# Reordering ScalarE, VectorE and TensorE around the query projections of a two-layer hybrid trunk

**Profiler page.** How to read it: one execution, slowest core, us unless ns; L and a number is a source line. 1 busy time by engine, 2 the same in 40 slices (tenths; PEclk the granted TensorE clock), 3 DMA queues, 4 the chain that set the end, 5 groups by cost and what they waited for, 6 DMA issues and landing times.

```text
span 552.1 us, 9060 instructions; the slowest of 8 cores (544.5 to 552.1 us)
## 1 busy us (share of the span) xinstructions
PE 499.8 (91%) x3558; PEld 414.4 (75%) x3558; DVE 332.2 (60%) x722; ACT 206.5 (37%) x474; POOL 41.4 (7%) x35
## 2 busy tenths in 40 slices
PE   2589979789988899989999999978999999999994
PEld 2356669567455555547989999978997899998993
DVE  0312398888686702874776546544542778986665
ACT  2425374662221435322142222111153653344544
POOL 0403333600000000000000000000000100020000
PEclk9589998899979999989999999999997999999998
DMA  8999900000743999999999999999999499999601
GB/s 239 335 341 316 337 8 0 1 0 2 229 144 126 308 333 336 341 327 327 340 332 338 341 330 337 339 338 342 341 326 340 157 321 331 342 350 327 242 1 39
DMA packets 21354, 140.84 MB, mean 255 GB/s; under 512 B 2368, under 2 KB 2496, under 8 KB 12224
## 3 DMA queue, kind: packets, MB, share of 16 engines
q1 hardware_dynamic: 21312, 140.27, 75.5%
HBM read 139.73 MB, written 0.52 MB: 254 GB/s over the span
## 4 chain that ended last, share of the span: by engine, by line
PE 56%; DMA 11%; DVE 7%; ACT 2%; issue 1%; SPq 0%; DVEq 0%; ACTq 0%
PE ps L1553 27%; DMA ada<-adr_dram 8%; PE ps L1562 7%; PE ps L1576 5%; PE ps L1484 3%; DMA slot<-ffn_dram 3%; DVE ada L797 2%; PE ps L1207 2%; PE ps L1328 2%; PE ps L1339 1%; PE ps L1622 1%; PE ps L1446 1%; DVE h L1061 1%; DVE mx L935 1%; PE ps L1478 1%
## 5 line engine op out<-in xcount | busy, mean ns | idle before, releaser
L1553 PE MATMUL ps<-h,slot 128*128 128x147 f32 (+1 forms) x1344 | 167.4, 281 | 5.9 <-DMA slot<-ffn_dram 4.6
L1553 PEld LDWEIGHTS ps<-h,slot 128*128 128x128 f32 x1344 | 164.1, 190 | 8.9 <-DMA slot<-ffn_dram 5.2
L797 DVE SCALAR_TENSOR_TENSOR ada<-ada,crow 128x1024 f32<-128x1024 f32 x60 | 72.2, 1221 | 30.8 <-DMA ada<-adr_dram 30.6
L733 ACT ACTIVATE cu<-ps,cst 128x145 f32<-128x145 f32 (+1 forms) x88 | 39.7, 462 | 99.9 <-PE ps L1553 97.9
L1084 DVE SCALAR_TENSOR_TENSOR cv<-ps,cst,cu 128x145 f32<-128x145 f32 (+1 forms) x88 | 31.5, 358 | 59.2 <-ACT cu L733 59.2
L1562 PE MATMUL ps<-gt,slot 128*128 128x145 f32 x352 | 47.3, 288 | 1.0 <-DVE gt L1103 0.8
L1562 PEld LDWEIGHTS ps<-gt,slot 128*128 128x128 f32 x352 | 44.8, 190 | 1.8 <-DVE gt L1103 1.4
L935 DVE TENSOR_REDUCE mx<-ps 128x1 f32<-128x512 f32 (+3 forms) x60 | 32.1, 591 | 11.5 <-PE ps L1328 11.5
L707 ACT ACTIVATE pr<-ps 128x588 f32<-128x588 f32 x40 | 24.4, 658 | 36.2 <-PE ps L1435 36.2
L739 ACT ACTIVATE sg<-cv 128x145 f32<-128x145 f32 (+1 forms) x44 | 14.0, 318 | 56.6 <-DVE cv L1085 56.6
L1085 DVE SCALAR_TENSOR_TENSOR cv<-ps,cst,cv 128x145 f32<-128x145 f32 (+1 forms) x88 | 31.7, 361 | 3.1
(11 more groups left out here) (212 smaller groups left out, 741.0 us busy)
## 6 DMA issues: line engine op xcount, KB each, us to landing
slot<-ffn_dram SPq DMA_DIRECT2D x44, 1536.0 KB, 19.7
ada<-adr_dram SPq DMA_DIRECT2D x60, 512.0 KB, 14.1
eu<-ade_dram SPq DMA_DIRECT2D x8, 1024.0 KB, 21.1
lu<-ade_dram SPq DMA_DIRECT2D x6, 1024.0 KB, 6.4
xb<-xk_dram SPq DMA_DIRECT2D x5, 1024.0 KB, 23.4
wq<-wq_dram SPq DMA_DIRECT2D x4, 1024.0 KB, 14.5
wo<-wo_dram SPq DMA_DIRECT2D x2, 2048.0 KB, 22.5
lp<-adr_dram SPq DMA_DIRECT2D x8, 512.0 KB, 8.4
```

The source lines that it names most:

```text
L733: act.activation(cu[g % 2][z][:, 0:w - 2], ps[:, 2 * (g % 2) + z, 1:w - 1], ACT.Identity, bias=cst[:, cw(l, 3, z) + i:cw(l, 3, z) + i + 1] ...
L797: dve.scalar_tensor_tensor(w[:, :], w[:, :], 1.0, crow[:, :], ALU.mult, ALU.mult, accum_out=macc[:, f:f + 1]).then_inc(ada_dve, 1)
L1553: mm = pe.matmul(ps[:, 2 * (g % 2) + z, 0:w], slot[g % NS][:, c:c + P], h[:, k, a:b], start=k == 0, stop=k == FT - 1)
```

**Old kernel.**

| | us |
|---|---|
| median of 3 runs | 553.89 (553.11 to 554.38) |
| the profiled execution, its own time | 553.92 |
| span of its slowest core (core 5) | 552.1 |
| spans of the cores | 544.5 to 552.1 |
| TensorE busy on core 5 | 499.8 (91%) |
| VectorE busy | 332.2 (60%) |
| ScalarE busy | 206.5 (37%) |
| GpSimd busy | 41.4 (7%) |

**Reference program.**

```python
def attention_mixer(hx, hc, wqkv, q_gain, k_gain, wo, need_ctx):   # 16 heads, 4 key heads, 64 wide
    # hx (1024 tokens), hc (256 context tokens): modulate(rmsnorm(x, norm_w), shift, scale)
    qx, kx, vx = project(hx)            # q = rmsnorm(q, q_gain), k = rmsnorm(k, k_gain), per head
    qc, kc, vc = project(hc)
    qx, kx = rope_2d(qx, tables), rope_2d(kx, tables)
    k_all, v_all = concatenate([kc, kx]), concatenate([vc, vx])
    ox = softmax(qx @ k_all.T * 64 ** -0.5) @ v_all, then @ wo     # per head
```

**Change tried.** On ScalarE the squares of block 2 move from ahead of the modulation of the own tokens to behind it, the modulation moves behind the squares of key tiles 0 and 1, and the 1/rms of blocks 2 and 3 and the copy of query block 3 change places. On VectorE tile 2 is taken after the key tables and the first rotation. On TensorE the own tokens' sum stands inside tile 2, and the sums of the context, the transposes of tiles 0 to 3 and the last head sums change places within tiles 4 and 5.

```diff
@@ ScalarE
             x_rstd(1)
             own_rstd()
-            x_squares(2)
...
-            own_modulated(0, FT // 2)
             k_squares(0)
-            own_modulated(FT // 2, FT)
             k_squares(1)
             k_rstd(0)
-            x_rstd(2)
+            own_modulated(0, FT)
+            x_squares(2)
             k_squares(2)
             k_squares(3)
             k_rstd(1)
             x_high(2)
             copied(0)
+            x_rstd(2)
             rstd_of(0)
             x_squares(3)
             copied(1)
             rstd_of(1)
             copied(2)
+            x_rstd(3)
             q_high(0)
             rstd_of(2)
-            x_rstd(3)
+            copied(3)
             x_squares(CB)
-            copied(3)
             rstd_of(3)
             x_rstd(CB)
             x_high(3)
@@ VectorE
             taken(1)
             own_scale()
-            taken(2)
             tables_gained()
             k_rope(0)
+            taken(2)
             taken(3)
@@ TensorE
             x_sums(1)
-            kv_tile(2)
-            x_sums(OB)
+            woven(2, [(2, [(x_sums, OB)])])
             kv_tile(3)
             project(0)
...
-            woven(4, [(2, [(head_sums, 3)]), (4, [(x_sums, CB), (key_turned, 0)]), (6, [(key_turned, 1)])])
-            woven(5, [(4, [(key_turned, 2)]), (6, [(key_turned, 3)])])
+            woven(4, [(2, [(key_turned, 0)]), (6, [(head_sums, 3)])])
+            woven(5, [(2, [(x_sums, CB)]), (4, [(key_turned, 1)]), (6, [(key_turned, 2)]), (8, [(key_turned, 3)])])
```

**Effect.** The kernel now needs 1.1% less time.

The changed kernel takes 548.09 us at the median, against 554.13 us for the kernel before in the same comparison: a ratio of 0.9891, with a 95% interval of 0.987 to 0.9911, so 6.0 us faster. In the experiments one die or both often ran at a lower granted clock, so their times are told as the mean span of the cores whose granted clock was above 0.95, beside the kernel before on the same chip, and as stage times from such cores. The changed kernel itself was not timed on those chips; what an experiment gives or takes against it is read from the stage times.

The account below looks back on a forecast made before the run. TensorE, starved by ScalarE in the query projections, was taken as the bound. 11 us saved ahead of the maxima, about 6 us given back: 553.9 - 5.0 = 548.9 us, between 545.5 and 552.3 us.

Parts of the forecast that it names:

- The first wait and the slow matmuls behind it: Query projections: squares of query block 0 some 5 us earlier, saving 4.0 us of TensorE waiting and 2.2 us of slow matmuls.
- The second wait: TensorE's later wait for query squares in the projections: 2.9 us goes, with a slow stretch of perhaps 2 us.
- The own sum pays for the reordering: Own tokens' sums go from 65.35 to about 61.2 us, paying for the reordering; first projection still starts at 71.07 us.
- The key tables, moved ahead of GpSimd's additions: On VectorE, the tables moved into its pause ahead of those additions take 1.5 to 2 us instead of 4.40.
- What is given back: Up to the maxima: about 6 us lost to a 2 us block 3 wait and a chain shortening by only some 5.5 us.
- What is left reaches the end: Behind the maxima: the chain ahead of the weight transfers moves with TensorE, so 5.0 us reaches the end, 548.9 us.
- That all 11 us and more would be given back: Rival: new waits for GpSimd's sums and first maxima, with slow matmuls, give 555.5 us; slower had chance 0.08.
- That one misplaced pair of instructions was the matter: Experiment's rival: moving only query block 0's squares and copy on ScalarE gains about 5 us, 548.5 or less; no chance given.

**Why the prediction was right, and where it was not.**

The forecast was 548.9 us, 5.0 us faster; the kernel takes 548.09 us, 6.0 us faster, with an interval that reaches from 4.9 to 7.2 us. Waits, clocks and matmul times below are those of the slowest core of each kernel, where nothing else is said. The main cause is the one that was forecast. TensorE had starved in the query projections because ScalarE and VectorE came late with work around the keys. With the own tokens' sum 4.1 us earlier and the orders that build on it, TensorE's 6.9 us of waits for the squares of query blocks are gone, its matmuls there run at the full granted clock (1.00 instead of 0.87), and the stage from the first projection to tile 4 falls from 25.1 to 20.3 us. What is left of this at VectorE's first row maximum, 5.4 us on the mean of the cores, is by TensorE's account 4.0 us of matmul time and only 1.4 us of waiting, as new waits took most of the old ones' place.

**The first wait and the slow matmuls behind it.** Forecast: the squares of query block 0 some 5 us earlier, 4.0 us of waiting and 2.2 us of slow matmuls saved. The squares come 6.0 us earlier, counted from the first projection (4.2 instead of 10.2 us), two microseconds before TensorE asks; the wait is gone, and the matmuls from the first projection to tile 4 take 19.27 us instead of 21.49. Full speed of this granted clock is the 2.4 GHz level; the slow ones follow waits of 3 to 4 us and run up to 1.7 times as long (6.38 us for 32 matmuls against 4.19 in the kernel before, 3.78 us for 16 against 2.26 where the own sum was put back). The Trainium skill, page "TensorE: Matmul & The Clock Gate", section "What's actually happening", has the clock of the array fall to 1.2 GHz when it idles; the trace agrees, at a granted clock of 0.66 from 80 to 90 us, around that wait, in the kernel before, and 1.00 from 75 to 85 us, around the same head sums, in the changed one.

**The second wait.** Forecast: 2.9 us of waiting, for the squares of a later query block, and perhaps 2 us of slow matmuls. The wait is gone, and the matmuls from tile 4 to the maxima take 1.7 us less (15.27 instead of 16.93).

**The own sum pays for the reordering.** Right, and shown: with the own sum alone put back behind tile 2, TensorE waited 4.15 us for GpSimd's sums of block 2, and the first row maximum came 3.8 us later (two cores), 70% of the 5.4 us that the change had brought up to there. The mean span of the cores was less than 1 us under that of the kernel before, with an error of 0.9 us, so that of the whole gain little or nothing was left.

**The key tables, moved ahead of GpSimd's additions.** They take 1.28 us, the forecast was 1.5 to 2, before they took 4.40. But the forecast put this down to their new place in VectorE's list, and that step failed: with the old VectorE order in the changed kernel the tables still took 1.28 us, because the early own sum is enough to free them. What VectorE's order saves is the tail of the first rotation: with the old order two instructions on 128x8 elements took 2.33 and 1.13 us instead of 0.17, each held until one of GpSimd's additions ended, and the first row maximum came 2.2 us later.

**What is given back.** The forecast had 2 us of waiting for the sums of block 3, and a chain to the maxima that shortens by only 5.5 us. Measured: 1.2 us for block 3, and the first row maximum 5.4 us earlier on the mean of the cores. That the 5.5 us came so near is in part luck: the forecast gave no working for them, and single groups of cores stand between 3.6 and 6.6 us apart. The forecast did not name the 1.8 us for the context's sum nor 2.0 us at the transposes of keys. It named the chain, and the experiments bear it out: with GpSimd's additions for block 3 and the context cut to 32 of 256 columns, which leaves out most of their squares, the two waits for sums went and the maxima came 3.5 to 4.0 us earlier still; with 1.7 us of context scaling moved out of ScalarE's way they came 1.0 to 1.5 us earlier. Neither removed the wait at the maxima (3.6 and 2.97 us); that VectorE's instructions just ahead of the reductions keep it is argued from their place and was not tried.

**What is left reaches the end.** Right: 5.4 us at the first row maximum, 5.6 at the first modulation piece behind the maxima, 6.0 us in the mean span and in the median. The first weight transfer behind the stage is issued 4.5 us earlier, counted from the first projection, as much as the row maxima of these two cores. The term of the sum that was too small is therefore the part kept, 5.0 us forecast and 5.4 to 6.0 measured: the forecast took 6 us for what is given back, where its own chain of 5.5 us out of 11 leaves 5.5. Where the last 0.4 us arises behind the maxima was not tried; the cores of one execution differ by more than that, by 0.9 us in this stage in the changed kernel and by 2.1 us before.

**The rivals.** That all 11 us and more would be given back did not happen. That one misplaced pair of instructions was the matter is ruled out: with only the squares and copy of query block 0 moved early in the kernel before, the first wait went, the waits for query squares still summed to 7.2 us, and the mean span did not change beyond its error of 0.9 us. The second half of the change (the later copies, sums and transposes) carries less than a third in this stage: without it 4.1 of 5.4 us remain. For the whole kernel that is not shown: without it the mean span was 3.9 us shorter than before, of 6.0 us.

**What to carry to other kernels.**

When an engine starves in a chain of waits, moving the late instruction alone may not help, as here, where the wait took the next name. Look for the earliest small result that lets a whole group of side work run in time that is idle anyway, here a sum of 0.41 us placed 4.1 us earlier in TensorE's list. And work out the gain at the next engine's own chain, not at the wait: 6.9 us of waits for query squares and some 4 us of matmul time removed bought the 5.4 us by which the chain to the row maxima became shorter.

**What the runs showed of the hardware.**

VectorE's instructions with two inputs in SBUF are held while GpSimd adds, also very small ones. With VectorE's old order put back in the changed kernel a 128x8 instruction starts at 67.87 us, 0.07 us behind GpSimd's addition of 2.37 us, and ends at 70.20 us, 0.03 us behind it; free, it takes 0.17 us. The next one slips in between two additions and takes 0.17 us, the third is held again, for 1.13 us. The two table products took 4.40 us beside GpSimd and 1.28 free of it. Half of a taking of a key tile, which has one input in PSUM and one in SBUF, took 0.48 us at 71.60 us in the changed kernel, in the middle of such an addition. The Trainium skill, page "SBUF — State Buffer", section "Who interferes with whom", calls the pair of ports that the two engines share an exclusive lock, held for a whole instruction, also between VectorE instructions with two inputs in SBUF and GpSimd instructions that read SBUF; the trace agrees for GpSimd's additions, down to 128x8 elements. GpSimd's memset of 4.37 us held none: in the changed kernel, core 1, an instruction with two inputs in SBUF takes its usual time beside it.

```profile
101.18 4.37 POOL L412 MEMSET k_l<- 1x5120 f32 x1
...
103.92 0.47 DVE L917 SCALAR_TENSOR_TENSOR krot<-krot,krs 128x294 f32<-128x294 f32 x1
```

So what counts in such a stage is whether an instruction of this kind falls due while GpSimd adds, more than its elements: it costs VectorE up to the rest of that addition.
